# Transposing the WKV operands at their use, in place of ahead of their storage

## The edit

The input stage makes no transposes and stores no token layout; v is stored as it is, with channels in the partitions. In the WKV stage the load of a tile's token slot brings B, K, A and v in the channel layout, and two new keys per tile, TB and TA, transpose them: TB does B and K, TA does A and v, 8 transposes of 128x128 each, and ScalarE copies the result over the slot. The keys of both tiles come before Z. The transposed v of tiles 6 and 7 is put in `y`, where it stays until G, so that its second load goes away.

```diff
     RING = 4
     SEQUENCE = [(0, x) for x in LOGITS]
-    for n in range(PAIRS + 1):
-        SEQUENCE += [(n, "norm")] if n < PAIRS else []
-        SEQUENCE += [(n - 1, x) for x in TURNS] if n >= 1 else []
-        SEQUENCE += [(n, "bonus")] if n < PAIRS else []
+    for n in range(PAIRS):
+        SEQUENCE += [(n, "norm"), (n, "bonus")]
         SEQUENCE += [(n + 1, x) for x in LOGITS] if n + 1 < PAIRS else []
...
             def store_chan(n):
                 s = n % 2
                 half, j = n // (PAIRS // 2), n % (PAIRS // 2)
+                sp.wait_ge(a_done, 3 * n + 3)
+                sp.dma_start(stored.val[:, half, :, j, :].rearrange("u p t -> p u t"), tiles_of(v_[:, s, :])).then_inc(chan_out[s], 16)
...
-            def store_turned(n):
-                s = n % 2
-                half, j = n // (PAIRS // 2), n % (PAIRS // 2)
-                turned = lambda x: tiles_of(tb[:, s, TURNS.index(x), :])
-                done = lambda x: sp.wait_ge(b_act, ACT_TAKES[n, x])
-                for x, dst in (("turn_b", stored.tok[TOK_B, 0:SLOTS]), ("turn_k", stored.tok[TOK_K, 0:SLOTS]),
-                               ("turn_a", stored.tok[TOK_A, 0:SLOTS]), ("turn_v", stored.val)):
-                    done(x)
-                    sp.dma_start(dst[:, half, :, j, :].rearrange("u p t -> p u t"), turned(x)).then_inc(tok_out[s], 16)
-                done("turn_own")
-                sp.dma_start(stored.tok[:, SLOTS, half, :, j, :].rearrange("q p t -> p q t"), turned("turn_own")[:, 0:3, :])\
-                  .then_inc(tok_out[s], 16)
-
...
 
-            def turns(n):
-                s = n % 2
-                for name, src, made in (("turn_b", hat[:, s, B_HAT, :], bhat), ("turn_k", hat[:, s, K_HAT, :], khat),
-                                        ("turn_a", hat[:, s, A_HAT, :], ahat), ("turn_v", v_[:, s, :], None)):
-                    free(n, name)
-                    if made is not None:
-                        pe.wait_ge(made, n + 1)
-                    for c in range(SLOTS):
-                        last = pe.transpose(bank(n, name)[:, P * c:P * c + P], src[:, P * c:P * c + P], g.ident)
-                    last.then_inc(b_full, 1)
-                free(n, "turn_own")
-                for i, q in enumerate((B_HAT, K_HAT, A_HAT)):
-                    last = pe.transpose(bank(n, "turn_own")[:, P * i:P * i + P], hat[:, s, q, T:E], g.ident)
-                last.then_inc(b_full, 1)
-
...
                 pe.matmul(bank(n, "norm"), g.head_ones, inv[:, :], start=True, stop=True).then_inc(b_full, 1)
-                if n >= 1:
-                    turns(n - 1)
                 if ahead:
                     proj(n + 1, 1)
...
                     proj(n + 1, 2)
-            turns(PAIRS - 1)
...
-
-            def take_turned(n):
-                s = n % 2
-                if n >= 2:
-                    act.wait_ge(tok_out[s], 16 * TOK_STORES * (n // 2))
-                for x, name in enumerate(TURNS):
-                    lo, hi = (0, 3 * OWN) if name == "turn_own" else (0, T)
-                    act.wait_ge(b_full, use(n, name) + 1)
-                    act.activation(tb[:, s, x, lo:hi], bank(n, name)[:, lo:hi], ACT.Copy).then_inc(b_act, 1)
...
                 act.activation(cum[:, s, :], cum[:, s, :], ACT.Exp, scale=LOG_DECAY).then_inc(ginv_done, 1)
-                if n >= 1:
-                    take_turned(n - 1)
                 if ahead:
                     take(n + 1, 0)
...
                     take(n + 1, 2)
-            take_turned(PAIRS - 1)
...
         turned = [("TT", a), ("TT", b)] if a >= N_FAR else []
-        return [(x, c) for x in ("Z", "V", "T") for c in (a, b)] + turned + [(x, c) for x in ("X", "R", "W") for c in (a, b)]
+        return [(x, c) for c in (a, b) for x in ("TB", "TA")] + [(x, c) for x in ("Z", "V", "T") for c in (a, b)] + turned + [(x, c) for x in ("X", "R", "W") for c in (a, b)]
...
     SEQ += [("C", FAR_STEPS + 1, d) for d in (0, 1)] + own(0, "U", "Y", "G") + own(1, "RB", "RK", "XO", "U", "Y", "G")
-    BY_ACT = ("V", "X", "R", "W", "U", "Y", "GR", "GM", "AD")
+    BY_ACT = ("V", "X", "R", "W", "U", "Y", "GR", "GM", "AD", "TB", "TA")
...
+        vals = [y[:, d, D // 2:D].rearrange("p (j m) -> p j m", m=P) for d in (0, 1)]
+        val_at = lambda c: vals[c - N_FAR] if N_FAR <= c < N_FAR + 2 else tok_slot(c)[:, V_PLANE]
...
                 half, u = TILES[c]
-                load_val(tok_slot(c)[:, 3], c, tok_in[c % B_RING])
-                sp.dma_start(tok_slot(c)[:, TOK_B:TOK_A + 1], stored.tok[:, u, half].rearrange("q p j m -> p q j m"))\
+                load_val(tok_slot(c)[:, V_PLANE], c, tok_in[c % B_RING])
+                sp.dma_start(tok_slot(c)[:, A_HAT:K_HAT + 1], stored.chan[:, u, half].rearrange("q p j t -> p q j t"))\
                   .then_inc(tok_in[c % B_RING], 16)
...
-            def load_own_val(c):
-                sp.wait_ge(pe_done, PE["X", c + 2])
-                load_val(tok_slot(c)[:, TOK_B], c, val_in[c % 2])
...
-            for c in (N_FAR, N_FAR + 1):
-                load_own_val(c)
...
+                elif x in ("TB", "TA"):
+                    pe.wait_ge(tok_in[c % B_RING], 16 * TOK_LOADS * (c // B_RING + 1))
+                    for i, q in enumerate((B_HAT, K_HAT) if x == "TB" else (A_HAT, V_PLANE)):
+                        for j in range(HALF_PAIRS):
+                            last = pe.transpose(ps[:, at[key] % RING, i, P * j:P * j + P], tok_slot(c)[:, q, j, :], g.ident)
                 elif x == "Z":
                     pe.wait_ge(ww_in[c % B_RING], 16 * 4 * (c // B_RING + 1))
                     pe.wait_ge(dve_done, DVE["NT", c])
                     last = straight(key, (token(nt[:, c, :]), token(ww[:, c % B_RING, PLAIN, :])))
                 elif x == "V":
...
                     pe.wait_ge(dve_done, DVE["KT", c])
-                    val = tok_slot(c)[:, 3]
+                    val = val_at(c)
                     last = straight(key, (token(kt[:, c, :]), lambda a, b, j: val[HEADS[a], j, HEADS[b]]))
...
-                    b_tok = tok_slot(c)[:, TOK_B]
+                    b_tok = tok_slot(c)[:, B_HAT]
                     last = straight(key, (token(tt[:, c % 2, :]), lambda a, b, j: b_tok[HEADS[a], j, HEADS[b]]))
                 elif x == "R":
                     pe.wait_ge(act_done, ACTS["X", c])
                     last = cross(key, (token(x_[:, c % 2, :]), token(kv_at(c))),
-                                 (row(tok_slot(c)[:, TOK_K]), row(tok_slot(c)[:, 3])))
+                                 (row(tok_slot(c)[:, K_HAT]), row(val_at(c))))
                 elif x == "W":
-                    last = cross(key, (row(tok_slot(c)[:, TOK_A]), token(x_[:, c % 2, :])))
+                    last = cross(key, (row(tok_slot(c)[:, A_HAT]), token(x_[:, c % 2, :])))
                 elif x == "C":
                     k, d = key[1:]
                     u, p = CHUNK[d][k]
...
                     pe.wait_ge(act_done, ACTS["U", c])
-                    if c < N_FAR + 2:
-                        pe.wait_ge(val_in[c % 2], 16)
                     pe.wait_ge(dve_done, DVE["RK", c])
-                    val = tok_slot(c)[:, TOK_B if c < N_FAR + 2 else 3]
+                    val = val_at(c)
                     last = straight(key, (token(rb[:, c % 2, :]), token(u_[:, c % 2, :])),
...
                         act.activation(dst, src, ACT.Sigmoid).then_inc(act_done, 1)
+                    continue
+                if x in ("TB", "TA"):
+                    slot, got = tok_slot(c), ps[:, at[key] % RING].rearrange("p b (j m) -> p b j m", m=P)
+                    if x == "TB":
+                        act.activation(slot[:, B_HAT:K_HAT + 1], got, ACT.Copy).then_inc(act_done, 1)
+                    elif N_FAR <= c < N_FAR + 2:
+                        act.activation(slot[:, A_HAT], got[:, 0], ACT.Copy)
+                        act.activation(val_at(c), got[:, 1], ACT.Copy).then_inc(act_done, 1)
+                    else:
+                        act.activation(slot[:, A_HAT:V_PLANE + 1:V_PLANE - A_HAT], got, ACT.Copy).then_inc(act_done, 1)
                     continue
                 if x == "V" and c == 0:
```

More of the change, by code:

```diff
@@ L1060, in __init__ @@
     def __init__(self, io):
-        chan, tok, val = (io[n].rearrange(f) for n, f in (("chan", "c p f -> (c p f)"), ("tok", "t f -> (t f)"),
-                                                         ("val", "t f -> (t f)")))
+        chan, val = io["chan"].rearrange("c p f -> (c p f)"), io["val"].rearrange("t f -> (t f)")
         n, own = 3 * PAIRS * P * E, 2 * PAIRS * P * OWN
@@ L1066, in __init__ @@
         self.chan_r = chan[n:n + own].rearrange("(d b p j t) -> d b p j t", d=2, **per)
-        self.tok = tok.rearrange("(q u b p j t) -> q u b p j t", q=3, b=2, **per)
         self.val = val.rearrange("(u b p j t) -> u b p j t", u=SLOTS, **per)
 A_HAT, B_HAT, K_HAT = range(3)
-TOK_B, TOK_K, TOK_A = range(3)
 def phase_rwkv_in(nc, sem, io, g, low, bonus, carry, pair_w):
```

(28 more changed lines are left out.)

## The program it belongs to

```python
def wkv7_scan(r, w, k, v, kk, a, s0):
    def step(s, inp):
        rt, wt, kt, vt, kkt, at = inp
        sa = jnp.einsum('dbhij,dbhj->dbhi', s, -kkt)
        s = s * wt[..., None, :] + sa[..., None] * (kkt * at)[..., None, :] + vt[..., None] * kt[..., None, :]
        return s, jnp.einsum('dbhij,dbhj->dbhi', s, rt)
    xs = tuple(jnp.moveaxis(t, 2, 0) for t in (r, w, k, v, kk, a))
    s, y = lax.scan(step, s0, xs)
    return jnp.moveaxis(y, 0, 2), s
```

## The kernel as it stood

| | before |
|---|---|
| median time | 1154.5 us |
| the profiled execution | 1150.59 us |
| its span, slowest core | 1148.8 us |
| PE busy | 875.7 us (76%) |
| DVE busy | 530.4 us (46%) |
| ACT busy | 272.7 us (24%) |
| POOL busy | 232.2 us (20%) |
| DMA bytes | 187.52 MB |

### Its profile

The page is one execution under the profiler, slowest core; times in us unless marked ns, Lnnn a source line. Parts: engine busy times, 40 slices in busy tenths (PEclk is TensorE's granted clock), DMA queues, the critical chain, the costliest instruction groups (busy, mean ns, idle before and its releaser), DMA issues. The chain is left out here.

```text
span 1148.8 us, 16774 instructions; the slowest of 8 cores (1131.9 to 1148.8 us)
## 1 busy us (share of the span) xinstructions
PE 875.7 (76%) x6905; PEld 536.7 (47%) x6905; DVE 530.4 (46%) x878; ACT 272.7 (24%) x510; POOL 232.2 (20%) x319
## 2 busy tenths in 40 slices
PE   5769998794978789999946452746877774888996
PEld 2357777751533344555523221543337773333442
DVE  0548887234688428687751276633105443100001
ACT  0053332033230226666640000011011112020001
POOL 1151111004453004232231048100008500000000
PEclk9879999787989889999976775868999887989998
DMA  9432222457652505556449836362852336946671
GB/s 275 166 98 84 92 74 68 132 193 166 195 178 83 176 33 176 174 171 216 123 126 294 247 97 197 110 230 99 260 157 78 94 95 217 348 166 219 248 301 73
DMA packets 101388, 187.52 MB, mean 163 GB/s; under 512 B 36032, under 2 KB 73216, under 8 KB 93760
## 3 DMA queue, kind: packets, MB, share of 16 engines
q1 hardware_dynamic: 101312, 186.45, 50.9%
HBM read 160.44 MB, written 25.99 MB: 162 GB/s over the span
## 5 line engine op out<-in xcount | busy, mean ns | idle before, releaser
L144 PE MATMUL rw_pa<-h,rw_w 128*128 128x512 f32 (+1 forms) x384 | 129.8, 496 | 5.3 <-PEq L2250 5.3
L144 PEld LDWEIGHTS rw_pa<-h,rw_w 128*128 128x128 f32 x384 | 65.0, 198 | 63.8 <-issue 63.8
L151 PE MATMUL ff_pu<-up_w,h 128*128 128x512 f32 x176 | 81.3, 618 | 8.4 <-DMA up_w<-in_w_gu 5.2
L252 PE MATMUL ada_ps<-ada_w,ada_wide 128*128 128x512 f32 x128 | 63.8, 659 | 26.2 <-DMA ada_w<-in_w_ada 26.2
L136 PE MATMUL cv_ps<-h_hi,cv_w_hi 128*128 128x512 f32 x160 | 65.9, 412 | 13.1 <-POOL h_lo L387 11.8
L545 DVE SCALAR_TENSOR_TENSOR cv_acc<-cv_pad,vec,cv_acc 128x512 f32<-128x512 f32 (+1 forms) x96 | 65.7, 684 | 4.0 <-POOL cv_pad L451 1.1
L136 PE MATMUL cv_ps<-h_hi,cv_w_lo 128*128 128x512 f32 x160 | 63.6, 398 | 0.0
L136 PE MATMUL cv_ps<-h_lo,cv_w_hi 128*128 128x512 f32 x160 | 63.5, 397 | 0.0
L151 PEld LDWEIGHTS ff_pu<-up_w,h 128*128 128x128 f32 x176 | 34.0, 197 | 53.8 <-issue 43.9
L2219 DVE TENSOR_TENSOR ff_hid<-ff_silu,ff_pu 128x256 f32<-128x256 f32 x11 | 4.6, 422 | 115.8 <-ACT ff_silu L2206 115.8
L1768 PE MATMUL wk_ps<-wk_ring,h 128*128 128x512 f32 x64 | 34.4, 700 | 31.0 <-DMA wk_ring<-in_w_m 31.0
(11 more groups left out here) (345 smaller groups left out, 1700.9 us busy)
## 6 DMA issues: line engine op xcount, KB each, us to landing
up_w<-in_w_gu SPq DMA_DIRECT2D x11, 2048.0 KB, 11.6
ada_w<-in_w_ada SPq DMA_DIRECT2D x8, 2048.0 KB, 15.0
wk_ring<-in_w_m SPq DMA_DIRECT2D x8, 2048.0 KB, 14.3
rw_w<-in_w_rkv SPq DMA_DIRECT2D x8, 1664.0 KB, 7.3
cv_w_raw<-in_w_xbc SPq DMA_DIRECT2D x24, 512.0 KB, 3.5
dn_w<-in_w_down SPq DMA_DIRECT2D x11, 1024.0 KB, 6.5
dt_z_w<-in_w_z SPq DMA_DIRECT2D x4, 2048.0 KB, 15.0
wk_ring<-in_w_ada SPq DMA_DIRECT2D x4, 2048.0 KB, 12.6
```

Source lines behind the costliest of these rows:

```text
L144: last = pe.matmul(out, w[:, k, :], x[:, k, cols], start=(k == 0), stop=(k == KD - 1))
L151: last = pe.matmul(out, x[:, k, 0:OWN], w[:, k, :], start=(first and k == 0), stop=(final and k == k_tiles - 1))
L252: last = pe.matmul(self.ps[:, n % self.banks, :], self.wide[:, k, :], wt[:, k, :], start=(k == 0), stop=(k == KD - 1))
```

## On the chip

The edit saved 0.99% of the run time.

The changed kernel took 1143.6 us, the kernel before 1155.4 us (medians of 20 runs each); the ratio is 0.9901, 95% interval 0.9875 to 0.9927, so 8 to 14 us faster. In some executions, whatever the kernel, the cores of a die show a lower granted clock and the time is longer; the ratios leave these out, five of the changed kernel's twenty runs among them and four of the seven with its token stores put back. The forecast was 1158 us with a range of 1139 to 1178: the time lies in the range, but on the other side of the time before.

A forecast was written before the change was run, and what follows sets the result against it. The prediction took TensorE to set the input stage's pace. From 1154.5 us it subtracted 22 given back by the input stage and added 26 in the WKV stage: 1158 us, range 1139 to 1178, no change by the 2% bound.

The forecast's parts named there:

- the price of the WKV stage: WKV stage: 160 transposes with their copies, 20 us after hiding, and Z behind its load, 6 us, add 26 us.
- TensorE sets the pace of the input stage: Input stage: TensorE is the limit, and its transposes, 3.08 us per pair of heads, come off.
- it has no gap: Input stage, between two pairs of heads: TensorE never waits, and one pair's transposes hold it for 3.08 us.
- VectorE's chain takes 3.6 of the 21.6 us: Input stage loop: with VectorE's dependences close behind TensorE, only 18 of 7 x 3.08 = 21.6 us come off.
- Behind the last pair nothing hides the transposes, 4.4 us: End of the input stage: the last 19 transposes are fully exposed, so removing them gives back about 4.4 us.
- the stores were off the path: Input stage: its stores do not set its time, so dropping them gains nothing; no separate size given.
- The WKV stage pays 5 us for each pair of tiles, a fifth of it hidden: WKV stage: transposes and copies cost 25 us for five pairs; late weights or solved blocks hide a fifth, leaving 20.
- Z behind the token load costs 6 us: WKV stage: product Z now runs after the token tile arrives, adding some 4 us at tiles 2 and 3, 2 elsewhere.

## Looking back

### Why the prediction was wrong

The kernel became 8 to 14 us faster where a change of +3.5 us was forecast. The main cause is that the input stage, whose pace TensorE sets, gave back 25.0 us (200.7 to 175.7), while the WKV stage, in which TensorE often waits, paid 16.4 us in the profile for 160 transposes that keep TensorE busy for 25.0, and for a Z behind its load. The changed kernel with the token stores alone put back kept the loop's gain (153.2 us against 153.6, and 172.2 before); the kernel before with the WKV half of the change alone became about 10 us slower (ratio 1.0089). The step that failed is the price of the WKV stage, 26 us: with 16 in its place the forecast's own sum is 22 - 16 = 6 us faster. By the times the stage paid 7 to 14 us in the kernel with the WKV half alone and 11 to 17 in the changed one (25.0 less the 8 to 14 gained), so its size is known only roughly; all of it lies well below 26.

- TensorE sets the pace of the input stage, and its 3.08 us of transposes per pair of heads come off: right. The pair went from 21.85 to 18.77 us. That it has no gap was not: TensorE was busy for 21.06 of the 21.85 us, and 0.78 of the 3.08 was its wait for one of ScalarE's copies, which went away with the transposes.
- VectorE's chain takes 3.6 of the 21.6 us: wrong in the main. No wait appeared in the steady loop, only one of 4.43 us for VectorE in the last pair; 18.6 us came off between the first and the last projection (six pairs' transposes, 6 x 3.08 = 18.5) and 1.6 more up to the last K array, 20.2 in all against 18.
- Behind the last pair nothing hides the transposes, 4.4 us, and the stores were off the path: 4.8 measured, but the size was right by luck. With the stores put back and no transposes the end of the stage took 16.9 us, against 17.8 before and 13.0 after. With both the transposes and as many stores (the WKV half of the change alone) it took 16.8. So the last transposes were hidden, by the issuing of the stores, and the gain came as the stores went: off the path in the loop, they were on it at the end.
- The WKV stage pays 5 us for each pair of tiles, a fifth of it hidden, 20 in all, and 6 for Z, 26: this step failed, in the share that is hidden. With the steps of the state chain (C) put back where they stood before the change, the whole WKV stage paid 8.9 us in the profile (7 to 11 by the times), copies and Z included, so about two thirds of the 25 us was hidden, not a fifth. At tiles 0 and 1 Z waits for solved blocks, and the transposes run in that time (0.3 us more in the changed kernel); at 6 and 7 the chain waits for the initial state (4.58 us), and they cost nothing when all stand ahead of that wait; at 2 and 3, 4 and 5, 8 and 9 the changed kernel's profile has 2.4 to 2.8 us each, where profiles of the same code differ by as much. With the steps put back and every transpose done twice, the stage took only 5.2 us more for 17.3 us more of busy TensorE.
- Z behind the token load costs 6 us: about 3 at most, and not clear of the noise. With Z put ahead of the transposes, tiles 2 to 5 gained 3.0 us, tiles 0 and 1 lost 2.5, and the kernel's time stayed the same (ratio 0.9909 against 0.9901).
- Not in the forecast at all: from tile 6 on the list of keys puts a pair of steps of the state chain (C) behind every fourth key, and TB and TA are counted too. That moved the first C step ahead of tile 7's transposes and of both Z. With the old places the kernel took 1137.5 us (ratio 0.9864 in place of 0.9901, so about 4 us less) and the WKV stage 7.5 us less in the profile, 6.1 of them at tiles 6 and 7. So 4 to 7.5 of the 16.4 us come from the new places of these steps and not from the transposes' own work.

That last point is an order of a queue: tile 7's transposes stood behind a product that waited 4.58 us for a load, and were not let past. The Trainium skill, in "PSUM — Partial Sum Buffer", section "Engine vs sequencer instructions", says that matrix products start and complete in program order; the trace agrees, with the transposes at 858.72 us, right behind the C step that started at 855.11.

### What to carry to other kernels

Work moved from a stage without gaps into one that waits is worth its full time where it leaves and only a part where it lands, here 3.08 of 3.08 us per pair of heads against 8.9 us for 25 busy. Before pricing a landing place, read what its engine waits for on each side of it: ahead of a wait for something else the work is free as far as it fits in, behind the wait for its own operand it is paid. And where a schedule is made by counting list entries, look at what new entries do to everything that is placed by the count; that cost 4 to 7.5 us here, against some 9 for the work itself. At the end of a stage look at the queue that issues the stores too: here it, and not the engine, held the next stage for 3.9 us.

### What was not expected of the hardware

The same 32 transposes took 3.66 us at tiles 0 and 1, right behind weight products, and 6.08 us at tiles 2 and 3, behind a wait of 17.73 us. The granted clock in the two stretches, with the transposes and products by the identity alone (changed kernel):

```profile
705.30:709.00 3.70, 3.63 (x32) 3.39 (x31) 0.00 (x0) 1.00 0.45 70
746.20:752.30 6.10, 6.06 (x32) 5.87 (x32) 0.00 (x0) 0.59 0.24 85
```

1.00 is 2.4 GHz, and 0.59 is a stretch mostly at the level of 1.2 GHz. It can be split where the granted clock changes:

```profile
746.20:751.10 4.90, 4.86 (x23) 4.89 (x24) 0.00 (x0) 0.50 0.29 106
751.20:752.30 1.10, 1.10 (x10) 0.89 (x8) 0.00 (x0) 1.00 0.00 0
```

TensorE had done nothing but transposes since its wait when the clock rose. What stood first behind this long wait took 1.7 times its time (6.08 us against 3.66), and the transposes took that place from the products that stood there before: in the kernel before, 32 products V took 1.97 us there, and behind the transposes 64 of them took 2.03.
